# Differential attention with query blocks outside and heads inside, and the output projection of finished tiles inside the attention loop

## The chip, the cores and the metric

One Trainium2 chip, eight cores, each with its own engines: PE (TensorE, matmuls), PEld (its weight loads), DVE (VectorE), ACT (ScalarE), POOL (GpSimd) and SP (SyncE, which here only issues DMAs). All eight cores run the same program, one sequence of the batch each, and don't talk to one another. The metric is the device time in microseconds of the slowest core, as a median over runs. TensorE's clock has two levels, 1.2 and 2.4 GHz; the profile shows the granted clock as a share of the upper one.

## The reference

One layer over x of shape (8, 2048, 1024): RMSNorm, one input projection to seven parts of 512 columns, and two branches on the same normalised input. Branch A (GLU, depthwise convolution of width 31, LayerNorm, swish, pointwise projection, gate) is not touched here. Branch B is differential attention with 4 heads; q and k have two halves of 64 columns per head, v has 128:

```python
s1 = einsum(q1, k1) * 64**-0.5;  s2 = einsum(q2, k2) * 64**-0.5
w = softmax(s1) - lam * softmax(s2)
o = einsum(w, v)                                  # per head, 128 columns
y_b = rmsnorm(o, head_g) * (1 - lam_init) * silu(b_gate)
x = x + concat([y_a, y_b]) @ w_out                # 1024 x 1024
return rmsnorm(x, final_norm_g)
```

## The kernel before

A core holds one sequence of 2048 rows, as 16 tiles of 128. Each engine runs its own list of instructions in order, and semaphores tie the lists together (`wait_ge`, `then_inc`); the order of all work is written out by hand. What comes before the attention (projection, rotary, convolution, pointwise projection) ends at about 277 us and is the same after the change.

**Attention loop.** 32 rounds; a round is one head and 256 queries, head outside and query block inside (`h, q8 = r // 8, r % 8`). A round has 8 chunks of two key tiles (`NP` = 8, `g` counts chunks, 256 in all). Per chunk PE computes the scores of both softmax halves (`scores`, L289, four matmuls into two of the four banks of `PA`), ACT takes the exponential of all 1024 columns (L410) into one of three `Eb` buffers, and PE multiplies them with the values (`pv`, L303, eight matmuls of 129 columns; the 129th column of `Vg` is one, so it sums the weights). PE's order is scores of chunk g+2, then values of chunk g; the scores wait until the exponential of chunk g has read its banks (L294). The values accumulate in `PB`, which holds two sets of two banks, used in turn by round (`st = r % 2`); a round's first values wait for the drain of two rounds before (L309).

**Drain.** At the end of a round DVE (`drain`, L553) reads the accumulators: a reciprocal, a product with lambda, and three combining instructions that write `at_o`. After every second round POOL squares (`square`, L697), DVE sums (L577), POOL makes the factors (`tail`, L703, L706), DVE scales by the head's gain (`head_norm`, L584) and POOL multiplies with the gate into `yb` (L709).

**Output.** SP transposes `yb` into the upper half of `yT` by DMA (`transpose_yb`, L765), by groups of four tiles that are finished when the last head has reached them. After the loop PE runs `out_tile` (L331) for 16 tiles, 16 matmuls each; DVE adds the residual (L606), ACT makes the row factor (`fin`, L413), DVE scales with the final gain `fgB` (L611), SP stores the tile. The last tile is split in halves (L620 to L636). The residual rows `xr` are loaded on SP's queue: six at about 264 us, seven from 277 us, then `fgB` (L763, waited for by DVE at L615 behind the loop), and three after the last scores. `wout` is loaded on POOL's queue (L692).

Of the kernel before, what the change touches and what calls it, by code (L numbers as in the profile page):

```python
# [6 lines left out]
F32 = mybir.dt.float32  # L7
# [21 lines left out]
NG_ITERS = 32 * NP  # L29


def build():
# [81 lines left out]
    junk5, _ = sb("junk5", [128, D], BF16, at=Z_at + 38912)  # L114
    xr_at = ([Z_at + 4096 * i for i in range(4)] + [Z_at + 30720, Z_at + 34816, W_at, W_at + 4096, Wc_at, Wc_at + 4096]
             + [u2_at + 4096 * i for i in range(3)] + [QT_at + 4096 * i for i in range(3)])
    xr = [sb("xr%d" % t, [128, D], F32, at=xr_at[t])[0] for t in range(NT)]

    PA = nc.alloc_psum_tensor("PA", [128, 4, 512], F32)
    PB = nc.alloc_psum_tensor("PB", [128, 4, 512], F32)  # L120
    PBb = PB[:].bitcast(BF16)

# [9 lines left out]
    d_xq = [sem("d_xq%d" % i) for i in range(3)]  # L132
# [10 lines left out]
    d_yq = [sem("d_yq%d" % i) for i in range(4)]  # L143
# [16 lines left out]
    ov = out.rearrange("(b p j) d -> j b p d", j=NPH, p=128)  # L160
    SLAB_VALUE = [16, 16, 16, 32, 32, 32, 48]
# [3 lines left out]
    def prog_pe():  # L165
# [123 lines left out]
        def scores(g):  # L289
            r, p = g // NP, g % NP  # L290
            h, q8 = r // 8, r % 8
            if g >= 2:
                pe.wait_ge(s_e, g - 1)
            for kp in range(2):  # L294
                kt = 2 * p + kp
                for j in range(2):
                    ins = pe.matmul(PA[:, 2 * (g % 2) + j, kp * 256:(kp + 1) * 256],  # L297
                                    lhsT=KT[64 * j:64 * j + 64, h, kt * 128:(kt + 1) * 128],
                                    rhs=QT[64 * j:64 * j + 64, h, q8 * 256:(q8 + 1) * 256], start=True, stop=True,
                                    skip_group_check=True)  # L300
            ins.then_inc(s_sc, 1)

        def pv(g):  # L303
            r, p = g // NP, g % NP
# [6 lines left out]
            for kp in range(2):  # L311
                kt = 2 * p + kp
                for j in range(2):
# [17 lines left out]
        def out_tile(t):  # L331
            acc, a = (PB if t % 4 >= 2 else PA), t % 2 * 2
            pe.wait_ge(d_yq[t // 4], 64)
            if t == 0:
                pe.wait_ge(d_wout, 16)
                pe.wait_ge(s_e, NG_ITERS)
            if t in (2, 3):
                pe.wait_ge(s_dr, 145 + 5 * t)
            if t >= 4:
                pe.wait_ge(s_res, t - 3)  # L340
            for hf in range(2):
                for ft in range(8):
                    ins = pe.matmul(acc[:, a + hf, :], lhsT=yT[:, ft, t * 128:(t + 1) * 128],  # L343
                                    rhs=wout[:, ft, hf * 512:(hf + 1) * 512], start=(ft == 0), stop=(ft == 7))
                if hf == 0 and t == NT - 1:
                    ins.then_inc(s_po, 1)
            ins.then_inc(s_po, 1)

        for t in range(NT):
            out_tile(t)  # L350


    def prog_act():
# [52 lines left out]
        for g in range(NG_ITERS):  # L406
            act.wait_ge(s_sc, g + 1)
            if g >= 3:
                act.wait_ge(s_pv, g - 2)  # L409
            act.activation(out=Eb[:, g % 3, :, :], in_=PA[:, 2 * (g % 2):2 * (g % 2) + 2, :], func=AF.Exp,  # L410
                           scale=0.125).then_inc(s_e, 1)

        def fin(t):  # L413
            act.wait_ge(s_res, t + 1)
# [29 lines left out]
        for t in range(NT - 1):  # L444
            fin(t)
# [427 lines left out]
```

## Time and profile before

| | us |
|---|---|
| median of 3 runs | 581.39 |
| lowest and highest run | 579.48, 582.44 |
| profiled execution, its span (slowest core, 6) | 579.7 |
| spans of the eight cores | 574.6 to 579.7 |
| exponentials, first to last start | 278.0 to 515.6 |
| DVE's first output residual to the end | 523.8 to 579.7 |

The profile is one execution. Times are microseconds from the start of the span. The stretches give busy time per engine and the number of instructions, then the granted clock, the DMA engines' share and their rate. In the timeline consecutive instructions of one kind are merged into a row, with idle time before them in brackets. Shares of the span: PE 95%, ACT 60%, DVE 45%, POOL 26%.

### The profile page before, as it was taken

What the parts mean: (1) busy time and instruction counts of PE and PEld (TensorE: products, weight loads), DVE (VectorE), ACT (ScalarE), POOL (GpSimd) and SP (SyncE); (2) the same over time, 40 slices, a digit from 0 to 9 for tenths busy, and PEclk for the clock granted to TensorE, in tenths of its full rate; (3) what the DMA queues carried; (4) which work ended last, traced back from release to release, by engine and by line L of the source; (5) the groups of instructions that cost most, each with busy time, mean ns of one, the idle gap of its engine ahead of it and who ended that gap; (6) DMA issues with size and microseconds to landing.
All of it is one profiled execution on the core that took longest, in us unless ns stands there. A gap on an engine that the chain in (4) does not pass through costs nothing.

```text
span 579.7 us, 12937 instructions; the slowest of 8 cores (574.6 to 579.7 us)
## 1 busy us (share of the span) xinstructions
PE 547.9 (95%) x4754; PEld 297.9 (51%) x4784; DVE 260.3 (45%) x475; ACT 346.6 (60%) x461; POOL 152.2 (26%) x164
## 2 busy tenths in 40 slices
PE   0799999999999999999989999999999999999995
PEld 0355444444444444444556666666666666664442
DVE  1477121353357896595323332222233333337766
ACT  2464211221100022692879999999999999964444
POOL 2232000046667876000012222222222222221000
PEclk9999999999999999999989999999999999999998
DMA  8976946150307358005891000000000001144334
GB/s 162 283 246 103 213 107 110 36 92 1 74 0 158 85 89 107 0 1 167 181 231 80 3 1 2 2 3 3 1 2 3 1 3 38 38 139 154 146 145 181
DMA packets 25052, 49.15 MB, mean 85 GB/s; under 512 B 11936, under 2 KB 16160, under 8 KB 23712
## 3 DMA queue, kind: packets, MB, share of 16 engines
q1 hardware_dynamic: 21440, 36.73, 21.0%
q0 software_dynamic: 3264, 11.54, 12.9%
q8 instruction: 40, 0.66, 0.5%
q14 instruction: 20, 0.16, 0.1%
q10 hardware_dynamic: 288, 0.07, 0.1%
HBM read 43.07 MB, written 8.39 MB: 89 GB/s over the span
## 4 chain that ended last, share of the span: by engine, by line
PE 55%; ACT 34%; issue 6%; DMA 3%; DVE 1%; ACTq 1%; POOL 0%; DVEq 0%; POOLq 0%
ACT Eb L410 33%; PE PA L196 24%; PE PA L203 10%; PE PA L343 5%; PE PB L241 5%; PE PB L343 4%; DMA wsl<-w_in 3%; PE PB L315 2%; PE PA L284 1%; PE PB L284 1%; PE PA L297 1%; PE PB L173 1%; ACTq L409 1%; PE PB L247 1%; PE PB L249 0%
## 5 line engine op out<-in xcount | busy, mean ns | idle before, releaser
L410 ACT ACTIVATE Eb<-PA 128x1024 bf16<-128x1024 f32 x256 | 235.6, 1119 | 15.3 <-PE PA L297 15.1
L315 PE MATMUL PB<-Vg,Eb 128*128 128x129 bf16 x2048 | 161.6, 222 | 2.2 <-issue 1.9
L315 PEld LDWEIGHTS PB<-Vg,Eb 128*128 128x128 bf16 x2048 | 117.0, 98 | 56.5 <-issue 56.4
L196 PE MATMUL PA<-hT,wsl 128*128 128x512 bf16 x628 | 137.7, 379 | 0.6
L297 PE MATMUL PA<-QT,KT 64*128 64x256 bf16 x1024 | 101.3, 272 | 1.5 <-ACT Eb L410 1.1
L196 PEld LDWEIGHTS PA<-hT,wsl 128*128 128x128 bf16 x640 | 62.6, 98 | 75.7 <-issue 0.4
L203 PE MATMUL PA<-wsl,hT 128*128 128x512 bf16 x241 | 57.3, 387 | 5.3 <-DMA wsl<-w_in 3.6
L562 DVE RECIPROCAL small<-PB 128x4 f32<-128x4 f32 x32 | 5.8, 183 | 117.6 <-PE PB L315 117.6
L697 POOL TENSOR_TENSOR at_t<-at_o 128x512 f32<-128x512 f32 x16 | 16.6, 1039 | 152.3 <-DVE at_o L570 152.3
L297 PEld LDWEIGHTS PA<-QT,KT 64*128 64x128 bf16 x1024 | 36.4, 93 | 30.3 <-issue 3.4
L387 ACT ACTIVATE csq<-cT 128x512 bf16<-128x512 f32 x16 | 10.1, 630 | 58.8 <-DVE cT L529 57.0
L203 PEld LDWEIGHTS PA<-wsl,hT 128*128 128x128 bf16 x248 | 23.7, 99 | 33.1 <-issue 8.1
L681 POOL TENSOR_TENSOR yt<-rA 128x512 bf16<-128x512 f32 x16 | 29.2, 1826 | 29.2 <-DVE rB L520 26.7
L377 ACT ACTIVATE thb<-PA 128x512 f32<-128x512 f32 x16 | 9.6, 597 | 44.0 <-PE PA L196 44.0
L241 PE MATMUL PB<-u,Wc 128*128 128x512 bf16 x141 | 33.3, 379 | 0.6 <-DVE cT L529 0.3
L415 ACT ACTIVATE junk<-xr 128x1024 bf16<-128x1024 f32 x15 | 15.8, 1056 | 29.5 <-DVE xr L606 29.5
L381 ACT ACTIVATE sga<-PA 128x512 bf16<-128x512 f32 x16 | 9.4, 597 | 40.0 <-PE PA L196 39.9
L681 POOL TENSOR_TENSOR yt<-rB 128x512 bf16<-128x512 f32 x16 | 30.8, 1923 | 0.0
L492 DVE SCALAR_TENSOR_TENSOR uT<-thb,PA 128x512 bf16<-128x512 f32 x16 | 11.0, 688 | 43.9 <-PE PA L196 41.1
L584 DVE SCALAR_TENSOR_TENSOR at_o<-at_o,small,hgB 128x128 f32<-128x128 f32 x64 | 18.2, 348 | 25.9 <-POOL small L706 25.9
L343 PE MATMUL PB<-wout,hT 128*128 128x512 bf16 x125 | 28.1, 379 | 0.2
L343 PE MATMUL PA<-wout,hT 128*128 128x512 bf16 x125 | 28.0, 379 | 0.2
(90 smaller groups left out, 487.4 us busy)
## 6 DMA issues: line engine op xcount, KB each, us to landing
xf<-x SPq DMA_DIRECT2D x16, 512.0 KB, 20.5
xr<-x SPq DMA_DIRECT2D x16, 512.0 KB, 9.6
out<-xr SPq DMA_DIRECT2D x15, 512.0 KB, 2.6
wsl<-w_in POOLq DMA_DIRECT2D x7, 1024.0 KB, 11.7
u<-uT SPq DMA_DIRECT2D x32, 64.0 KB, 4.0
QT<-yt SPq DMA_DIRECT2D x16, 128.0 KB, 5.9
KT<-yt SPq DMA_DIRECT2D x16, 128.0 KB, 2.3
wpw<-w_pw POOLq DMA_DIRECT2D x4, 512.0 KB, 7.0
```

The costliest lines, as they stand in the source:

```text
L196: ins = pe.matmul(PA[:, g % 4, :], lhsT=wsl[:, slot, dt, col * 128:(col + 1) * 128], rhs=hT[:, dt, tc * 512:(tc + 1) * 512], start=(dt == ...
L203: ins = pe.matmul(PA[:, g % 4, :], lhsT=hT[:, dt, tt * 128:(tt + 1) * 128], rhs=wsl[:, slot, dt, :], start=(dt == 0), stop=(dt == 7))
L241: ins = pe.matmul(PB[:, g % 2, :], lhsT=Wc[:, g % 4, b, :], rhs=u2[:, g, b:b + TAU], start=(b == 0), stop=(b == NBL - 1))
L284: ins = pe.matmul(acc[:, j, :], lhsT=wpw[32 * j:32 * j + 32, g, et * 128:(et + 1) * 128], rhs=sT[32 * j:32 * j + 32, g, :], start=(g == 0) ...
L297: ins = pe.matmul(PA[:, 2 * (g % 2) + j, kp * 256:(kp + 1) * 256], lhsT=KT[64 * j:64 * j + 64, h, kt * 128:(kt + 1) * 128], rhs=QT[64 * j: ...
L315: ins = pe.matmul(PB[:, 2 * st + q2, j * 256:j * 256 + 129], lhsT=Eb[:, g % 3, j, kp * 256 + q2 * 128:kp * 256 + (q2 + 1) * 128], rhs=Vg[: ...
L343: ins = pe.matmul(acc[:, a + hf, :], lhsT=yT[:, ft, t * 128:(t + 1) * 128], rhs=wout[:, ft, hf * 512:(hf + 1) * 512], start=(ft == 0), sto ...
L410: act.activation(out=Eb[:, g % 3, :, :], in_=PA[:, 2 * (g % 2):2 * (g % 2) + 2, :], func=AF.Exp, scale=0.125).then_inc(s_e, 1)
L415: act.activation(out=junk5[:], in_=xr[t][:], func=AF.Square, accum_out=small[:, SS5 + t:SS5 + t + 1]).then_inc(s_f, 1)
L584: ins = dve.scalar_tensor_tensor(out=at_o[:, rb, i, :], in0=at_o[:, rb, i, :], scalar=small[:, RSA + 4 * rb + i:RSA + 4 * rb + i + 1], in1 ...
L681: pool.tensor_tensor(out=o, in0=i0, in1=i1, op=op).then_inc(s_add, 1)
L697: pool.tensor_tensor(out=at_t[:, rb, :, :], in0=at_o[:, rb, :, :], in1=at_o[:, rb, :, :], op=ALU.mult).then_inc(s_sq, 1)
```

## The change

The loops are turned: a round is still one head and 256 queries, but the four heads of a query block now follow one another (`h = r % 4`, `q8 = r // 4`), so that two tiles are finished after every four rounds. From the boundary ahead of round 6 on, PE runs one half output tile (`out_group`, eight matmuls into bank 6 or 7) between the scores and the first values of the round: 26 half tiles in the loop, the last six behind it. DVE adds its residual in the same round and makes the sum of squares itself (`row_squares`), POOL the factor (`row_factor`), DVE scales (`final_norm`). SP transposes two tiles every four rounds, stores a tile every two rounds and loads five residual tiles into buffers that stores have freed. The value accumulators have one set of two banks (4 and 5); DVE copies it to `ob` at a round's end and the next round's first values wait for that copy. The exponentials have four chunks of buffer instead of three, and the values signal every key tile. DVE's wait for `fgB` stands ahead of the first drain. Residual loads ahead of `fgB`: eleven instead of thirteen.

```diff
+        def scores(c):
+            r = c // NP
+            h, q8 = r % 4, r // 4
+            if c >= 2:
+                pe.wait_ge(s_e, c - 1)
+            for i in range(4):
+                kp, j = i // 2, i % 2
+                kt = c % NP * 2 + kp
+                ins = pe.matmul(PS[:, 2 * (c % 2) + j, kp * 256:(kp + 1) * 256],
+                                lhsT=KT[64 * j:64 * j + 64, h, kt * 128:(kt + 1) * 128],
+                                rhs=QT[64 * j:64 * j + 64, h, q8 * 256:(q8 + 1) * 256], start=True, stop=True,
+                                skip_group_check=True)
+            ins.then_inc(s_sc, 1)
...
+        def pv(u):
+            c, kp = u // 2, u % 2
+            r, kt = u // NT, u % NT
+            h = r % 4
+            if u == 0:
+                pe.wait_ge(s_ya, 14)
+            if kt == 0 and r > 0:
+                pe.wait_ge(s_dc, r)
+            if kp == 0:
+                pe.wait_ge(s_e, c + 1)
+            for j in range(2):
+                e = 2 * c % NE + j
+                for q2 in range(2):
+                    lo = kp * 256 + q2 * 128
+                    ins = pe.matmul(PV[:, q2, j * 256:j * 256 + 129], lhsT=Eb[:, e, lo:lo + 128],
+                                    rhs=Vg[:, kt, h, 0:129], start=(kt == 0 and j == 0), stop=(kt == NT - 1),
                                     skip_group_check=True)
-            ins.then_inc(s_sc, 1)
-
-        def pv(g):
-            r, p = g // NP, g % NP
-            h, st = r // 8, r % 2
-            if p == 0 and r < 2:
-                pe.wait_ge(s_ya, 14 + 2 * r)
-            if p == 0 and r >= 2:
-                pe.wait_ge(s_dr, 5 * (r - 1))
-            pe.wait_ge(s_e, g + 1)
-            for kp in range(2):
-                kt = 2 * p + kp
-                for j in range(2):
-                    for q2 in range(2):
-                        ins = pe.matmul(PB[:, 2 * st + q2, j * 256:j * 256 + 129],
-                                        lhsT=Eb[:, g % 3, j, kp * 256 + q2 * 128:kp * 256 + (q2 + 1) * 128],
-                                        rhs=Vg[:, kt, h, 0:129], start=(kt == 0 and j == 0), stop=(kt == NT - 1),
-                                        skip_group_check=True)
             ins.then_inc(s_pv, 1)
...
+        def out_group(k):
+            t, hf = k // 2, k % 2
+            bank = out_bank(k)
+            if k == 0:
+                pe.wait_ge(d_wout, 16)
+                pe.wait_ge(s_ya, 16)
+            if k % 4 == 0 and k < 28:
+                pe.wait_ge(d_yq[t // 2], 32)
+            if k in (28, 30):
+                pe.wait_ge(d_yq[t - 7], 16)
+            if 2 <= k < 28:
+                pe.wait_ge(s_res, k - 1)
+            for ft in range(8):
+                ins = pe.matmul(PS[:, bank, :], lhsT=yT[:, ft, t * 128:(t + 1) * 128],
+                                rhs=wout[:, ft, hf * 512:(hf + 1) * 512], start=(ft == 0), stop=(ft == 7),
+                                skip_group_check=True)
+            ins.then_inc(s_po, 1)
...
-        for g in range(NG_ITERS):
-            if g + 2 < NG_ITERS:
-                scores(g + 2)
-            pv(g)
...
+        for c in range(NCH):
+            if c + 2 < NCH:
+                scores(c + 2)
+            for u in range(2 * c, 2 * c + 2):
+                if u % NT == 0 and u // NT >= FIRST_OUT:
+                    out_group(u // NT - FIRST_OUT)
+                pv(u)
+        for k in range(NR - FIRST_OUT, 2 * NT):
+            out_group(k)
...
+            if 2 * c + 2 > NE:
+                act.wait_ge(s_pv, 2 * c + 2 - NE)
+            act.activation(out=Eb[:, 2 * c % NE:2 * c % NE + 2, :], in_=PS[:, 2 * (c % 2):2 * (c % 2) + 2, :],
+                           func=AF.Exp, scale=0.125).then_inc(s_e, 1)
...
+        act.wait_ge(s_ssq, 13)
+        fin(13)
+        fin(14)
         fin_last()
...
-            dve.wait_ge(s_pv, 8 * r + 8)
+            dve.wait_ge(s_pv, NT * (r + 1))
+            if r > 0:
+                dve.wait_ge(s_dr, 5 * r)
+            dve.tensor_copy(out=ob[:, :, :, 0:129],
+                            in_=PV[:].rearrange("p b (j c) -> p b j c", j=2)[:, :, :, 0:129]).then_inc(s_dc, 1)
             if hh == 0 and sr >= 2:
                 dve.wait_ge(s_tail, sr - 1)
-            dve.reciprocal(out=zr, in_=Ov[:, :, :, 128]).then_inc(s_dr, 1)
+            dve.wait_ge(s_dc, r + 1)
+            dve.reciprocal(out=zr, in_=ob[:, :, :, 128]).then_inc(s_dr, 1)
...
+        def residual(k):
+            t, hf = k // 2, k % 2
+            dve.wait_ge(s_po, k + 1)
+            if k == 0:
+                dve.wait_ge(d_xr, 16 * NXR)
+            if t >= NXR and hf == 0:
+                dve.wait_ge(d_xq[t - NXR], 16)
+            part = xr[t][:, hf * 512:(hf + 1) * 512]
+            dve.tensor_tensor(out=part, in0=PS[:, out_bank(k), :], in1=part,
+                              op=ALU.add).then_inc(s_res, 1)
+
+        def row_squares(t):
+            dve.wait_ge(s_res, 2 * t + 2)
+            if t > 0:
+                dve.wait_ge(s_ssq, t)
+            dve.scalar_tensor_tensor(out=junk5[:], in0=xr[t][:], scalar=1.0, in1=xr[t][:], op0=ALU.mult,
+                                     op1=ALU.mult, accum_out=small[:, SS5 + t:SS5 + t + 1]).then_inc(s_ssq, 1)
+
+        def final_norm(t):
+            if t < 13:
+                dve.wait_ge(s_frs, 2 * t + 2)
+            else:
+                dve.wait_ge(s_f, 3 * (t - 13) + 3)
+            dve.scalar_tensor_tensor(out=xr[t][:], in0=xr[t][:], scalar=small[:, RS5 + t:RS5 + t + 1], in1=fgB[:],
+                                     op0=ALU.mult, op1=ALU.mult).then_inc(s_out, 1)
+
         dve.wait_ge(s_sil, NGR)
-        for r in range(32):
+        dve.wait_ge(d_fg, 16)
+        for r in range(NR):
             drain(r)
+            k = r + 1 - FIRST_OUT
+            if 0 <= k < NR - FIRST_OUT:
+                residual(k)
+                if k % 2 == 1:
+                    row_squares(k // 2)
+                elif k >= 2:
+                    final_norm(k // 2 - 1)
...
-        residual(0)
-        dve.wait_ge(d_fg, 16)
...
+        final_norm(12)
+        for t in (13, 14):
+            residual(2 * t)
+            residual(2 * t + 1)
+            if t == 14:
+                final_norm(13)
         last = NT - 1
-        dve.wait_ge(s_po, NT)
-        dve.wait_ge(d_xq[2], 16)
-        dve.tensor_tensor(out=xr[last][:, 0:512], in0=acc_of(last)[:, 0, :], in1=xr[last][:, 0:512],
-                          op=ALU.add).then_inc(s_res, 1)
-        final_norm(last - 1)
-        dve.wait_ge(s_po, NT + 1)
-        dve.tensor_tensor(out=xr[last][:, 512:1024], in0=acc_of(last)[:, 1, :], in1=xr[last][:, 512:1024],
-                          op=ALU.add).then_inc(s_res, 1)
+        residual(2 * last)
+        final_norm(14)
+        residual(2 * last + 1)
...
+        def row_factor(t):
+            pool.wait_ge(s_ssq, t + 1)
+            pool.tensor_scalar(out=small[:, LN5 + t:LN5 + t + 1], in0=small[:, SS5 + t:SS5 + t + 1], scalar1=1.0 / D,
+                               scalar2=EPS, op0=ALU.mult, op1=ALU.add).then_inc(s_frs, 1)
+            pool.wait_ge(s_frs, 2 * t + 1)
+            pool.tensor_tensor(out=small[:, RS5 + t:RS5 + t + 1], in0=small[:, LN5 + t:LN5 + t + 1],
+                               in1=small[:, MHALF:MHALF + 1], op=ALU.pow).then_inc(s_frs, 1)
...
-        for t in range(6, 13):
+        for t in range(6, NXR):
             load_xr(t, d_xr)
         sp.dma_start(out=fgB[:], in_=fin_g.partition_broadcast(128)).then_inc(d_fg, 16)
...
+        for b in range(5, 33):
+            if b % 4 == 1 and b < 32:
+                q = (b - 5) // 4
+                sp.wait_ge(s_tail, 2 * q + 2)
+                for t in range(2 * q, 2 * q + 2):
+                    transpose_yb(t, d_yq[q])
+            if b % 2 == 0 and b >= 8:
+                t = (b - 8) // 2
+                store(t)
+                if 1 <= t <= NT - NXR:
+                    reload(t - 1)
+        sp.wait_ge(s_tail, 16)
+        transpose_yb(14, d_yq[7])
+        transpose_yb(15, d_yq[8])
+        for t in range(13, NT - 1):
+            store(t)
```

## Rows read from the trace of the kernel before

**Rows 1.** Three stretches: busy us of each engine, clock, DMA.

```profile
core 6: us, PE busy (x) PEld busy (x) DVE busy (x) ACT busy (x) POOL busy (x), PEclk, DMA share, GB/s
380.00:400.00 20.00, 20.00 (x265) 13.07 (x264) 4.52 (x15) 20.00 (x23) 3.40 (x4) 1.00 0.01 2
294.00:296.00 2.00, 2.00 (x19) 1.39 (x18) 0.00 (x0) 1.27 (x2) 0.00 (x0) 0.50 1.05 174
304.00:306.00 2.00, 2.00 (x29) 1.33 (x28) 1.02 (x5) 2.00 (x3) 1.16 (x1) 1.00 1.01 412
```

**Rows 2.** The exponentials, line 410: count, duration min/median/max, first and last start.

```profile
L410 ACT ACTIVATE Eb<-PA x256: 1017/1138/1141, 278.0 to 515.6; 128x1024 bf16<-128x1024 f32 x128
```

**Rows 3.** The chain of waits around 291 us: start, us, what.

```profile
290.96 1.87 issue
...
293.53 0.54 PE PA L297 x4
294.07 0.98 PE PB L315 x8
```

**Rows 4.** Timeline of PE and ACT: start, us, engine, line, what [idle before].

```profile
287.00 0.63 PE L315 MATMUL PB<-Vg,Eb 128*128 128x129 bf16 x8
290.89 1.14 ACT L410 ACTIVATE Eb<-PA 128x1024 bf16<-128x1024 f32 x1
...
295.75 1.02 ACT L410 ACTIVATE Eb<-PA 128x1024 bf16<-128x1024 f32 x1 [0.50 <-PE PA L297]
296.50 0.39 PE L297 MATMUL PA<-QT,KT 64*128 64x256 bf16 x4
296.82 0.63 PE L315 MATMUL PB<-Vg,Eb 128*128 128x129 bf16 x8
297.05 5.60 ACT L410 ACTIVATE Eb<-PA 128x1024 bf16<-128x1024 f32 x6 [0.27 <-PE PA L297]
297.38 0.39 PE L297 MATMUL PA<-QT,KT 64*128 64x256 bf16 x4
```

**Rows 5.** Timeline of a round's boundary in the loop.

```profile
398.88 7.71 ACT L410 ACTIVATE Eb<-PA 128x1024 bf16<-128x1024 f32 x8
...
400.16 0.39 PE L297 MATMUL PA<-QT,KT 64*128 64x256 bf16 x4
400.30 0.18 DVE L562 RECIPROCAL small<-PB 128x4 f32<-128x4 f32 x1 [5.71 <-PE PB L315]
400.49 0.63 PE L315 MATMUL PB<-Vg,Eb 128*128 128x129 bf16 x8
```

**Rows 6.** Timeline behind the loop.

```profile
516.89 0.61 PE L315 MATMUL PB<-Vg,Eb 128*128 128x129 bf16 x8 [0.30 <-ACT Eb L410]
...
525.27 5.12 SPq L767 DMA_TRANSPOSE hT<-yb  x4
...
531.15 7.07 PE L343 MATMUL PA<-wout,hT 128*128 128x512 bf16 x32
...
538.06 7.07 PE L343 MATMUL PB<-wout,hT 128*128 128x512 bf16 x31
...
569.48 1.22 DVE L606 TENSOR_TENSOR xr<-PB,xr 128x1024 f32<-128x1024 f32 x1 [1.03 <-PE PB L343]
...
572.64 1.28 DVE L611 SCALAR_TENSOR_TENSOR xr<-xr,small,fgB 128x1024 f32<-128x1024 f32 x1
...
573.84 0.68 DVE L626 TENSOR_TENSOR xr<-PB,xr 128x512 f32<-128x512 f32 x1
```

**Rows 7.** SP's issues ahead of the gain, and the gain's landing, line 763.

```profile
264.45 18.25 SPq L745 DMA_DIRECT2D xr<-x  x13
282.75 0.59 SPq L763 DMA_DIRECT2D fgB<-fin_g  x1
...
DMA to landing us min/median/max: 25.9/25.9/25.9
```

**Rows 8.** Landing of the transposes, line 767.

```profile
DMA to landing us min/median/max: 2.3/2.4/4.3
```

More of the change, by code:

```diff
@@ L28 @@
 NP = NT // 2
-NG_ITERS = 32 * NP
+NR = 32
+NU = NR * NT
+NE = 8
+NCH = NU // 2
+FIRST_OUT = 6
+NXR = 11
 def build():
@@ L113, in build @@
     fgB, _ = sb("fgB", [128, D], F32, at=u2_at + 12288)
[L114 to L121, printed above, removed]
+    junk5, _ = sb("junk5", [128, D], BF16, at=Z_at + 36928)
+    xr_at = ([Z_at + 4096 * i for i in range(4)] + [Wc_at, Wc_at + 4096, W_at, W_at + 4096]
+             + [u2_at + 4096 * i for i in range(3)])
+    xr = [sb("xr%d" % t, [128, D], F32, at=xr_at[t % NXR])[0] for t in range(NT)]
+    PS = nc.alloc_psum_tensor("PS", [128, 8, 512], F32)
+    PA = PS[:, 0:4, :]
+    PB = PS[:, 4:8, :]
+    PBb = PS[:].bitcast(BF16)[:, 4:8, :]
+    PV = PS[:, 4:6, :]
     pe, act, dve, pool, sp = nc.tensor, nc.scalar, nc.vector, nc.gpsimd, nc.sync
@@ L131, in build @@
     d_xr, d_o = sem("d_xr"), sem("d_out")
-    d_xq = [sem("d_xq%d" % i) for i in range(3)]
+    d_xq = [sem("d_xq%d" % i) for i in range(NT - NXR)]
+    d_ot = [sem("d_ot%d" % i) for i in range(NT - NXR)]
     s_xtp, s_pj, s_cm, s_sm, s_pw, s_sc, s_pv, s_po = [
@@ L142, in build @@
     s_nrm = sem("dve_headnorm")
-    d_yq = [sem("d_yq%d" % i) for i in range(4)]
+    d_yq = [sem("d_yq%d" % i) for i in range(9)]
+    s_dc, s_ssq, s_frs = sem("dve_free"), sem("dve_ssq"), sem("pool_frs")
     s_mem, s_rs, s_add, s_cb, s_sq, s_hrs, s_tail = [
@@ L160, in build, with out_bank @@
     ov = out.rearrange("(b p j) d -> j b p d", j=NPH, p=128)
+    def out_bank(k):
+        return 6 + k % 2 if k < 28 else k - 28
     SLAB_VALUE = [16, 16, 16, 32, 32, 32, 48]
@@ L609, in final_norm @@
-        def final_norm(t):
-            dve.wait_ge(s_f, 3 * t + 3)
-            dve.scalar_tensor_tensor(out=xr[t][:], in0=xr[t][:], scalar=small[:, RS5 + t:RS5 + t + 1], in1=fgB[:],
-                                     op0=ALU.mult, op1=ALU.mult).then_inc(s_out, 1)
-        residual(0)
-        dve.wait_ge(d_fg, 16)
-        for t in range(1, NT - 1):
-            residual(t)
-            final_norm(t - 1)
-        last = NT - 1
-        dve.wait_ge(s_po, NT)
-        dve.wait_ge(d_xq[2], 16)
@@ L760, in prog_sp, with transpose_yb, store, reload @@
         sp.wait_ge(s_pw, 4)
-        for t in range(6, 13):
+        for t in range(6, NXR):
             load_xr(t, d_xr)
         sp.dma_start(out=fgB[:], in_=fin_g.partition_broadcast(128)).then_inc(d_fg, 16)
-        def transpose_yb(qc):
-            sp.wait_ge(s_tail, 13 + qc)
-            for t in range(4 * qc, 4 * qc + 4):
-                sp.dma_start_transpose(out=yT[:, 4:8, t * 128:(t + 1) * 128], in_=yb[:, t, :]).then_inc(d_yq[qc], 16)
-        for qc in range(3):
-            transpose_yb(qc)
-        sp.wait_ge(s_sc, NG_ITERS)
-        for t in range(13, NT):
-            load_xr(t, d_xq[t - 13])
-        transpose_yb(3)
-        for t in range(NT - 1):
-            sp.wait_ge(s_out, t + 1)
-            sp.dma_start(out=ov[t // 4, t % 4], in_=xr[t][:]).then_inc(d_o, 16)
+        def transpose_yb(t, done):
+            sp.dma_start_transpose(out=yT[:, 4:8, t * 128:(t + 1) * 128], in_=yb[:, t, :]).then_inc(done, 16)
+        def store(t):
+            sp.wait_ge(s_out, t + 1)
+            sp.dma_start(out=ov[t // 4, t % 4], in_=xr[t][:]).then_inc(d_ot[t] if t < NT - NXR else d_o, 16)
+        def reload(t):
+            sp.wait_ge(d_ot[t], 16)
+            load_xr(NXR + t, d_xq[t])
+        for b in range(5, 33):
[14 more added lines that the diff above has]
+            store(t)
         ol = ov[3, 3]
```

89 lines of the change are left out of this document (24 added, 65 removed).

## The prediction

> **What bounds the kernel now.** I read the stretches first. In the attention loop (278 to 518 us) TensorE and ScalarE are both shown busy all the time, with the DMA engines idle in the middle of it [rows 1]. The reader is to see that busy shares cannot say which of the two has room, so the next view is the list of the exponentials: 256 of them, the first at 278.0 and the last at 515.6 us, 1.02 us each after a wait and 1.14 when queued [rows 2]. One stall in TensorE's value products (1.87 us, then a stretch at half clock [rows 3]) delayed them early on, by 3.3 us as worked out below. Without it the pace is (237.6 - 3.3)/255 = 0.92 us per chunk (two key tiles of one head and 256 queries).
>
> The stall shows what TensorE can do when it is behind and waits for nobody. The scores that start at 297.38 reuse the banks of the exponential that began at 295.75 and ended at 296.77, so they had been free for 0.6 us; yet the step from scores to values is 0.32 us and from values to the next scores 0.56 [rows 4]. So TensorE's own pace is 0.88 us per chunk against ScalarE's 0.92: each chunk leaves TensorE 0.04 us, a round of eight chunks 0.3 us. In steady state the scores start 0.14 us after the exponential that frees their banks (398.88 + 1.14 = 400.02, scores at 400.16) and the values 0.33 us later [rows 5]. The loop is bound by ScalarE with TensorE right behind it.
>
> After the loop TensorE is the bound: 32 output matmuls go from 531.15 to the next one's start at 538.06, 0.216 us each, so 1.73 us for a half tile of eight [rows 6]. From the last value product (516.89 + 0.61 = 517.5 us, called T) to the end of the span are 62.2 us, 55.3 of them those 256 matmuls.
>
> **The sum's base.** The span is 579.7 us; the runs' median is 581.4, so 1.7 us are added at the end.
>
> **Part 1: 26 half tiles move into the loop.** Take the end of exponential c as 0 at a round's boundary. Scores c+2 start at 0.14; the output group is queued behind them and starts at 0.47; its eight matmuls put the values of chunk c to 2.20 and scores c+3 to 2.20 + 0.56 = 2.76. An exponential that waits for scores starts 0.55 us after them (296.50 to 297.05 [rows 4]), so at 3.31. Without the group scores c+3 start at 1.06 and their exponential is recorded at 1.61; its 1.14 instead of 1.02 us [rows 2] is 0.12 of queueing, so it really works from 1.73. The delay is 1.58 us. Scores are only two chunks ahead of the exponentials, so ScalarE runs dry behind the group, and the deeper buffer for exponentials (four chunks in place of three) doesn't change it, as it stands behind the bound. Nothing catches up later: from there ScalarE goes at 0.92 again. Bounds: at best the group also eats the 0.3 us that a round leaves TensorE, 1.73 - 0.28 = 1.45; at worst it passes whole, 1.73. 26 x 1.58 = 41.1 us (37.7 to 45.0).
>
> A rule of the Trainium skill speaks against this: its page Perfetto Trace Analysis, in Identifying the Most-Contended Engine, says that matmul busy time is a bad measure of TensorE's headroom and that the busy share of weight loads is a good one. Here that share is 13.07 of 20 us [rows 1]; by it a third of each round would be free, more than the 1.73 us, and this term would be near zero. The paces in [rows 4] speak against the rule for this loop; it stands below as a rival.
>
> **Part 2: one value accumulator set, copied out.** The first values of a round now wait for the copy of the round before. The nearest row for 516 elements from PSUM is the 512-element residual, 0.68 us; VectorE starts its first drain instruction 0.28 us after the exponential's end (400.30 against 400.02) [rows 5, 6]. So the values may start at 0.28 + 0.68 + 0.10 = 1.06 instead of 0.47. With an output group ahead of them (from boundary 6 on) that lies under its 1.73 us. Boundaries 2 to 5 have no cover: 0.59 late, less 0.16 of slack, 0.43 each, 1.7 us (0 to 4). In covered rounds VectorE has copy and drain (to 2.4), residual (3.1), squares or final scaling (1.28, to 4.4 [rows 6]), then head norm until about 8 of 8.9 us; a copy that is late by a microsecond still lies under the group.
>
> **Part 3: the final gain is awaited ahead of the first drain.** VectorE's wait for the gain's load (fgB) moves from behind the loop to ahead of round 0's drain. Queued behind it on VectorE are that drain and its copy; the values of round 1 wait for the copy, scores stop two chunks later, and ScalarE stops. The load is issued on SP's queue at 282.75 behind 13 residual loads and lands 25.9 us later, at 308.65 [rows 7]; round 0 is done by 287.0, when round 1's values start [rows 4]. The old order had nobody wait for this load until behind the loop. The change puts two loads fewer ahead of it: 1.05 MB at the 412 GB/s shown at 304 us [rows 1] is 2.5 us, so it lands at about 306.1. Copy to 306.9, values at 307.0: 20.0 us late. Then comes the clock: after the 1.87 us stall TensorE's granted clock showed 0.50 [rows 1], its 1.2 GHz level, with chunks of 0.54 + 0.98 = 1.52 us [rows 3] for the 3.7 us up to 296.50; here as much, 3.7 x (1 - 0.92/1.52) = 1.5 us, less 0.1 of queue. The old stall falls inside the wait and is gone: exponentials went from 290.89 to 297.05 for three chunks [rows 4], 6.16 - 2.76 = 3.4, less the 0.1 caught up after it, so 3.3 us back. Net 20.0 + 1.4 - 3.3 = 18.1 us. Bounds: 15 (two loads fewer save 5 us, as they share the engines with the output weights) to 21 (they save nothing).
>
> **Part 4: the tail.** Only six half tiles stay behind the loop. Tile 13's two run to T + 3.5. Tile 14 needs the last round's chain. Before, its transposes were issued at 525.27, T + 7.8 [rows 6]; the copy adds 0.7. SP now also has the store of tile 12 ahead of them, released by a scaling of 1.28 us right after the last head norm, at the same moment as the chain: 0.4 us of issue. So issue at T + 8.9; a transpose lands in 2.4 us, 4.3 at most [rows 8]; with the store's traffic beside it I take 2.9: T + 11.8. TensorE has then been idle for over 8 us, and I charge one stretch at the lower clock, 1.8 us. Four groups: 6.9 + 1.8, ending at T + 20.5. Tile 14's residual starts at T + 17.2; before, the gap from there to the last half residual was 569.48 to 573.84 [rows 6]; with the halves in the new order it is about 4.0, and from the last residual to the end 5.9. T + 27.1, against 62.2: 35.1 us saved (33 to 38).
>
> **Sum.** 579.7 + 41.1 + 1.7 + 18.1 - 35.1 = 605.5 us of span, with the 1.7 us about 607 us: slower by 4.4%. What else moves costs nothing. In-loop transposes: a tile's rows are gated about 9.3 us after its last round's end (head norm until 8, then POOL), issue and landing take 1.3 + 2.4 [rows 6, 8], so 13 us, and the group that needs them stands two rounds, 17.8 us, behind that end; 4.8 us are spare, and each microsecond beyond them would hold PE once per four rounds. SP's stores wait for scalings that come earlier in the same rounds than its transposes. The squares go to VectorE and the factors to POOL, busy 4.5 and 3.4 of 20 us [rows 1]. The second signal per chunk on TensorE has no row: nothing up to the 0.04 us of slack that hides it; I take nothing.
>
> **Rivals.** *A: TensorE takes the groups in its gaps.* If weight loads and scores overlapped so that a round had 1.7 us free, the 41.1 us would go: 566 us, faster. It decides the sign from a delay per group of 0.59 us (581.4 = 607.2 - 26 x 0.99). For it: the shown gaps between weight loads. Against: the 0.88 us pace while nobody held TensorE, and an in-order queue with two chunks of scores. What the Trainium skill's page named above says of the weight loads would come to this. Chance 0.06.
> *B: the gain's load doesn't hold the loop,* since it comes in before the residual loads queued ahead of it have finished. Then 607.2 - 18.1 = 589. For it: the queue is spread over 16 engines. Against: its 25.9 us, and DMA engines still full at 304 us [rows 1, 7]. Chance 0.12.
> *C: in-loop DMA starves TensorE's instructions,* as at 290.96 when the DMA engines were full. 18 stores and reloads in the loop, four of them meeting such a 3.3 us stall: 13 us, 620. For it: that stall. Against: 15 stores beside TensorE after the loop without one. Chance 0.08.
>
> **How the numbers follow.** My forecast has 0.70, its own range 598 to 613 from the bounds above (a few of them together); 0.04 is left for what I don't see. The range of 588 to 616 takes in most of B. Within 0.5% (578.5 to 584.3) is about what a measurement of this kernel can tell from no change: faster is A, 0.06; same 0.03, where A takes half; slower 0.91.
>
> **What the profile after would show.** VectorE's first drain and the second round's values at about 306 us, and ScalarE idle for some 18 us before that, with a stretch at 0.50 clock behind it. From the seventh round on an idle time of ScalarE of about 1.6 us per round, 26 times, and rounds of 8.9 us; without it I am wrong on part 1. About 8 us without matmuls before tile 14. I would be wrong altogether if the gain came in before 290 us and ScalarE had no idle time at the boundaries.

## The result and the profile after

The changed kernel takes 607.41 us (median of 4 runs, 607.31 to 607.49); the kernel before took 581.37 us on the same chip (4 runs, 579.48 to 582.44). The ratio is 1.045, with a 95% interval of 1.0428 to 1.0473. The profiled execution of after spans 606.4 us on its slowest core, 26.7 us more than before. In some executions the four cores of one die were granted a lower clock and took longer; times and ratios here leave these executions out, and where a chip gave no others, the cores of its other die are compared.

First the exponentials (count, duration min/median/max, first and last start), the line that answers to [rows 2].

```profile
L426 ACT ACTIVATE Eb<-PS x256: 1017/1042/1130, 277.7 to 577.2; 128x1024 bf16<-128x1024 f32 x128
```

They take 299.5 us from the first to the last, 61.9 more than before. The waits of the whole span (who waits for what: us, times, longest) say where ScalarE stood idle.

```profile
ACT Eb L426 <- PE PS L310: 73.0, 34, 20.3
DVE ob L578 <- DMA fgB<-fin_g: 25.4, 1, 25.4
PE PS L330 <- DVE ob L578: 23.0, 5, 19.9
PE PS L348 <- DMA hT<-yb: 8.6, 1, 8.6
```

The longest wait of each of the first three is one event, which the chain of waits shows from its cause on (start, us, what).

```profile
280.61 24.73 DMA fgB<-fin_g
...
305.50 0.70 DVE ob L578
306.21 0.24 issue
306.45 1.03 PE PS L330 x8
307.47 0.54 PE PS L310 x4
308.01 0.98 PE PS L330 x8
```

The gain's load is issued at 280.61 and lands 24.7 us later. VectorE's first copy starts at 305.50 and TensorE's values of the second round at 306.45, which started at 287.00 before [rows 4]. Behind the wait the chunks take 0.54 + 0.98 us, as in [rows 3], and the stretches (busy us and count of PE, PEld, DVE, ACT, POOL, then the granted clock, DMA share, GB/s) show TensorE at the lower of its two levels, 1.2 GHz, until about 311 us. The fourth stretch is to be compared with [rows 1]; the last is from the tail.

```profile
306.00:308.00 2.00, 1.55 (x13) 0.98 (x14) 1.55 (x6) 0.00 (x0) 0.00 (x0) 0.50 0.00 0
308.00:310.00 2.00, 2.00 (x20) 1.39 (x19) 0.00 (x0) 1.33 (x2) 0.00 (x0) 0.50 0.00 0
310.00:312.00 2.00, 2.00 (x22) 1.08 (x21) 0.00 (x0) 1.50 (x2) 0.00 (x0) 0.71 0.00 0
380.00:400.00 20.00, 20.00 (x240) 12.28 (x239) 9.92 (x22) 17.16 (x20) 4.14 (x6) 1.00 0.17 55
588.00:591.00 3.00, 0.00 (x0) 0.00 (x0) 0.67 (x2) 1.55 (x4) 0.48 (x1) 0.50 0.63 219
```

From 380 to 400 us TensorE is shown busy all the time, as before, but ScalarE only 17.16 of 20 us: it now waits for TensorE once per round. The timeline of one round says why; it answers to [rows 5].

```profile
383.02 0.39 PE L310 MATMUL PS<-QT,KT 64*128 64x256 bf16 x4
383.24 0.69 DVE L578 COPY ob<-PS 128x516 f32<-128x516 f32 x1 [4.54 <-PE PS L330]
...
383.35 1.90 PE L348 MATMUL PS<-wout,hT 128*128 128x512 bf16 x8
...
385.09 0.62 PE L330 MATMUL PS<-Vg,Eb 128*128 128x129 bf16 x8
...
385.64 0.39 PE L310 MATMUL PS<-QT,KT 64*128 64x256 bf16 x4
...
386.12 1.75 DVE L633 SCALAR_TENSOR_TENSOR xr<-xr,small,fgB 128x1024 f32<-128x1024 f32 x1
386.19 7.60 ACT L426 ACTIVATE Eb<-PS 128x1024 bf16<-128x1024 f32 x8 [1.47 <-PE PS L310]
...
392.15 0.70 DVE L578 COPY ob<-PS 128x516 f32<-128x516 f32 x1 [0.94 <-PE PS L330]
```

The scores come at 383.02, the output group at 383.35, the values only at 385.09 and the next scores at 385.64; ScalarE is idle for 1.47 us and then works through eight chunks. The next scores follow every 0.88 us at first and every 0.92 us at the round's end, where ScalarE sets the pace again. The copies of successive rounds stand at 383.24, 392.15 and 401.06: 8.91 us per round, and all but a few of the 26 rounds take that long, on every core. Last the tail, which answers to [rows 6].

```profile
578.40 0.61 PE L330 MATMUL PS<-Vg,Eb 128*128 128x129 bf16 x8 [0.30 <-ACT Eb L426]
...
578.85 3.62 PE L348 MATMUL PS<-wout,hT 128*128 128x512 bf16 x16
...
586.19 1.28 DVE L633 SCALAR_TENSOR_TENSOR xr<-xr,small,fgB 128x1024 f32<-128x1024 f32 x1
586.41 2.07 POOL L741 TENSOR_TENSOR yb<-at_o,Gt 128x512 bf16<-128x512 f32 x1 [1.39 <-DVE at_o L605]
...
588.55 2.54 SPq L812 DMA_TRANSPOSE hT<-yb  x2
...
591.11 8.71 PE L348 MATMUL PS<-wout,hT 128*128 128x512 bf16 x32 [8.65 <-DMA hT<-yb]
```

T, the end of the last value product, is 578.40 + 0.61 = 579.0; the span ends 27.4 us later instead of 62.2. The two half tiles left with inputs of their own are done at T + 3.5, and then TensorE waits 8.65 us for the last tiles' transposes.

### The profile page after: what moved, and what is told of

The parts are those of the page before. It is cut to its first block, busy times and chain, and to the rows that moved or that the text cites. A ratio compares the mean times of both kernels' runs of the same rounds, so it can differ in the third digit from the quotient of the medians.

```text
span 606.4 us, 13119 instructions; the slowest of 8 cores (602.5 to 606.4 us)
## 1 busy us (share of the span) xinstructions
PE 547.5 (90%) x4784; PEld 294.8 (49%) x4784; DVE 303.2 (50%) x548; ACT 329.6 (54%) x409; POOL 163.1 (27%) x190
## 4 chain that ended last, share of the span: by engine, by line
PE 85%; DMA 7%; ACT 2%; DVE 2%; issue 2%; POOL 1%; SPq 1%; DVEq 0%; ACTq 0%; POOLq 0%
PE PS L209 23%; PE PS L330 22%; PE PS L310 13%; PE PS L216 9%; PE PS L348 9%; PE PS L254 5%; DMA fgB<-fin_g 4%; DMA wsl<-w_in 3%; PE PS L297 2%; ACT Eb L426 1%; PE PS L186 1%; DVE ob L578 1%; SPq L791 1%; PE PS L260 0%; PE PS L262 0%
## 5 line engine op out<-in xcount | busy, mean ns | idle before, releaser
L426 ACT ACTIVATE Eb<-PS 128x1024 bf16<-128x1024 f32 x256 | 238.7, 1048 | 73.3 <-PE PS L310 73.0
L330 PE MATMUL PS<-Vg,Eb 128*128 128x129 bf16 x2048 | 161.4, 222 | 23.3 <-DVE ob L578 23.0
L330 PEld LDWEIGHTS PS<-Vg,Eb 128*128 128x128 bf16 x2048 | 119.4, 98 | 78.5 <-issue 72.3
L209 PE MATMUL PS<-hT,wsl 128*128 128x512 bf16 x640 | 138.3, 379 | 0.0
L310 PE MATMUL PS<-QT,KT 64*128 64x256 bf16 x1024 | 101.2, 274 | 1.3 <-ACT Eb L426 1.1
L209 PEld LDWEIGHTS PS<-hT,wsl 128*128 128x128 bf16 x640 | 62.6, 98 | 75.5
L348 PE MATMUL PS<-wout,hT 128*128 128x512 bf16 x256 | 61.7, 388 | 8.6 <-DMA hT<-yb 8.6
L216 PE MATMUL PS<-wsl,hT 128*128 128x512 bf16 x248 | 58.3, 389 | 4.6 <-DMA wsl<-w_in 3.2
L310 PEld LDWEIGHTS PS<-QT,KT 64*128 64x128 bf16 x1024 | 32.5, 94 | 29.5 <-issue 2.9
L254 PE MATMUL PS<-u,Wc 128*128 128x512 bf16 x144 | 33.4, 379 | 0.3 <-DVE cT L546 0.3
```

Of the source, the lines that this page charges most:

```text
L209: ins = pe.matmul(PA[:, g % 4, :], lhsT=wsl[:, slot, dt, col * 128:(col + 1) * 128], rhs=hT[:, dt, tc * 512:(tc + 1) * 512], start=(dt == ...
L216: ins = pe.matmul(PA[:, g % 4, :], lhsT=hT[:, dt, tt * 128:(tt + 1) * 128], rhs=wsl[:, slot, dt, :], start=(dt == 0), stop=(dt == 7))
L254: ins = pe.matmul(PB[:, g % 2, :], lhsT=Wc[:, g % 4, b, :], rhs=u2[:, g, b:b + TAU], start=(b == 0), stop=(b == NBL - 1))
L310: ins = pe.matmul(PS[:, 2 * (c % 2) + j, kp * 256:(kp + 1) * 256], lhsT=KT[64 * j:64 * j + 64, h, kt * 128:(kt + 1) * 128], rhs=QT[64 * j: ...
L330: ins = pe.matmul(PV[:, q2, j * 256:j * 256 + 129], lhsT=Eb[:, e, lo:lo + 128], rhs=Vg[:, kt, h, 0:129], start=(kt == 0 and j == 0), stop= ...
L348: ins = pe.matmul(PS[:, bank, :], lhsT=yT[:, ft, t * 128:(t + 1) * 128], rhs=wout[:, ft, hf * 512:(hf + 1) * 512], start=(ft == 0), stop=( ...
```

## The experiments

The theory was the prediction's sum: the gain's wait costs about 18 us, each half tile in the loop nearly as much as it saves behind it, an uncovered copy about half a microsecond, and the tail gives back 35. The rivals were that the wait is harmless (B), that TensorE has room for the groups if they are placed better (A), and that in-loop transfers starve TensorE (C). Edits are against the changed kernel unless said otherwise. The runs stand on three chips: experiments 1, 3, 4 and 5 on one (kernel before 583.29 us, 17 runs), 2, 8 and the second run of 6 on another (583.46 us, 15 runs), the first run of 6 and 7 on a third. Kernels of different chips are compared by their ratios.

**1. The gain awaited late.** VectorE's wait goes to the first final scaling; the load stays where it is.

```diff
         def final_norm(t):
+            if t == 0:
+                dve.wait_ge(d_fg, 16)
...
-        dve.wait_ge(d_fg, 16)
         for r in range(NR):
```

> The changed kernel with one edit: the wait for the final gain stands ahead of the first final scaling (in the eighth round) instead of ahead of the first drain. Theory (the gain's load holds the first drain, its copy and so the loop): the 20 us idle time of ScalarE at 287 to 308 us is gone, a stall of TensorE of some 2 to 3 us while the DMA engines are full may come back as in the kernel before, and the time falls by about 18 us, 607.4 to 589. Rival (the full DMA engines hold TensorE there by themselves, through its instructions, and the gain's wait only stands where the time is lost): 600 or more.

Measured: 593.11 us, ratio 1.0157 (1.0122 to 1.0192), which is 2.8% or some 17 us below the changed kernel's 1.045. The wait is the largest net cost, and rival B falls. The exponentials now go from 281.2 to 561.9 us, 280.7 instead of 299.5. Not all of the 19.9 us is won, since the stall that the wait had swallowed is back, in this timeline of PE and ACT. What ends it the profile does not show ("issue"):

```profile
296.19 0.51 PE L330 MATMUL PS<-Vg,Eb 128*128 128x129 bf16 x6 [1.58 <-issue]
...
297.18 3.77 ACT L426 ACTIVATE Eb<-PS 128x1024 bf16<-128x1024 f32 x4 [1.52 <-PE PS L310]
```

The same run shows the rounds that have no output group yet, and so the price of the copy by itself:

```profile
308.06 0.70 DVE L578 COPY ob<-PS 128x516 f32<-128x516 f32 x1 [1.42 <-PE PS L330]
...
315.85 0.40 PE L310 MATMUL PS<-QT,KT 64*128 64x256 bf16 x4
316.07 0.70 DVE L578 COPY ob<-PS 128x516 f32<-128x516 f32 x1 [5.49 <-PE PS L330]
...
317.01 0.61 PE L330 MATMUL PS<-Vg,Eb 128*128 128x129 bf16 x8 [0.77 <-DVE ob L578]
```

The values wait for the copy: they start 1.16 us behind the scores (315.85 to 317.01) instead of 0.33 [rows 5]. The round takes 316.07 - 308.06 = 8.01 us where eight chunks of 0.92 would take 7.35: 0.66 us per uncovered boundary.

**2. The gain loaded first.** The wait stays ahead of the first drain; the load goes ahead of the five residual loads from line 807 on.

```diff
+        sp.dma_start(out=fgB[:], in_=fin_g.partition_broadcast(128)).then_inc(d_fg, 16)
         for t in range(6, NXR):
             load_xr(t, d_xr)
-        sp.dma_start(out=fgB[:], in_=fin_g.partition_broadcast(128)).then_inc(d_fg, 16)
```

> The changed kernel with one edit on SP's queue: the final gain's load goes ahead of the five residual loads that follow the pointwise projection, instead of behind them; the wait stays ahead of the first drain. Theory (the load is late because it stands behind residual loads in its queue): it lands some 5 us after its issue at 277 us, before the first drain, and the time falls as in e1_gain_late, 2.9%, to a ratio of 1.016. Rival (the load is slow by itself, or the DMA engines are full whatever the order): lands after 300 us and stays at 1.045.

Measured: 592.99 us, ratio 1.0155 (1.0127 to 1.0183), the same as experiment 1. Landing, from the view of the load's line:

```profile
DMA to landing us min/median/max: 6.5/6.5/6.5
```

6.5 us instead of 24.7, issued at 279.8, so it is there at 286.3, before the first drain. What costs 18 us is thus neither the wait nor the load alone, but a wait that stands behind a queue: removing either end of the pair gives the same time.

**3. The early wait put into the kernel before.** One part of the change alone; the wait behind the loop goes.

```diff
         dve.wait_ge(s_sil, NGR)
+        dve.wait_ge(d_fg, 16)
         for r in range(32):
```

> The kernel before with one edit: the wait for the final gain ahead of the first drain. Theory: the load lands at about 308.7 us as in the profile before, drain 0 ends at about 310.3; with two accumulator sets it is the third round's values that wait, which began at 297.7: 12.7 us, and about 1.5 us for the lower clock behind it, so 581.4 + 14 = 595. Rival (the wait is hidden by the second accumulator set): 581. A second one (the gain's load is late only in the changed kernel): also 581.

Measured: 598.73 us, ratio 1.0255 (1.0228 to 1.0282), or 14.9 us. With two accumulator sets one round more can be done before TensorE stops:

```profile
312.31 0.18 DVE L562 RECIPROCAL small<-PB 128x4 f32<-128x4 f32 x1 [28.11 <-DMA fgB<-fin_g]
...
314.12 1.02 PE L315 MATMUL PB<-Vg,Eb 128*128 128x129 bf16 x8 [12.05 <-DVE small L562]
```

The load comes even later here (312 us, behind thirteen residuals), yet TensorE waits 12.05 us rather than 19.9: with the second set one more round passes ahead of the stop. So the wait's place and the single set cost more together than the wait does alone.

**4. The groups spread over the round** (on top of experiment 1). One of the eight output matmuls goes ahead of each chunk's values; residual, squares and store follow one round later.

```diff
+            if c // NP >= FIRST_OUT:
+                out_group(c // NP - FIRST_OUT, [c % NP])
             for u in range(2 * c, 2 * c + 2):
-                if u % NT == 0 and u // NT >= FIRST_OUT:
-                    out_group(u // NT - FIRST_OUT)
                 pv(u)
```

> As e1_gain_late, but each half output tile is spread over its round: one of its eight matmuls between the scores and the values of each of the eight chunks, instead of all eight at the boundary. Theory (TensorE itself has only 0.04 us per chunk free): a chunk takes 0.88 + 0.216 = 1.10 us, a round 8.8 instead of 8.9, so about 3 us less than e1_gain_late, 586. Rival (TensorE has room, and only the block of eight in an in-order queue makes ScalarE run dry): rounds go back to about 7.4 us, some 40 us less than e1_gain_late, 549.

Measured: 607.26 us, ratio 1.0393 (1.036 to 1.0426), 2.3% or 14 us slower than experiment 1. Both expectations missed. The timeline of a chunk and of the boundary behind it:

```profile
384.11 0.39 PE L310 MATMUL PS<-QT,KT 64*128 64x256 bf16 x4
...
384.44 0.39 PE L350 MATMUL PS<-wout,hT 128*128 128x512 bf16 x1
...
384.67 0.62 PE L330 MATMUL PS<-Vg,Eb 128*128 128x129 bf16 x8
...
385.21 0.39 PE L310 MATMUL PS<-QT,KT 64*128 64x256 bf16 x4
...
389.86 0.70 DVE L581 COPY ob<-PS 128x516 f32<-128x516 f32 x1 [5.29 <-PE PS L330]
389.94 0.39 PE L350 MATMUL PS<-wout,hT 128*128 128x512 bf16 x1
...
390.81 0.61 PE L330 MATMUL PS<-Vg,Eb 128*128 128x129 bf16 x8 [0.48 <-DVE ob L581]
...
399.29 0.69 DVE L581 COPY ob<-PS 128x516 f32<-128x516 f32 x1 [1.08 <-PE PS L330]
```

A chunk takes 385.21 - 384.11 = 1.10 us, which is TensorE's 0.88 plus one matmul of 0.22: no gap takes it in. That part was as the theory had it, and it settles rival A: TensorE has no room, however the group is placed. What the theory overlooked is that the group at the boundary also hides the copy. With one matmul in front the values start 0.87 us behind that matmul (389.94 to 390.81) instead of the 0.23 of a chunk without a copy (384.44 to 384.67), so 0.64 late, and as TensorE is then the bound nothing makes up for it: rounds of 399.29 - 389.86 = 9.43 instead of 8.91, and 26 x 0.52 = 13.5 of the 14 us measured. The busy share of weight loads in this loop is 11.35 of 20 us. The Trainium skill (Perfetto Trace Analysis, Identifying the Most-Contended Engine) names that share, beside the share of peak arithmetic, as a measure of TensorE's headroom; by the share of weight loads alone, as the prediction weighed it, over 40% would be free. For this loop the measurement decides, and it is none.

**5. Fewer groups in the loop** (on top of experiment 1). 20 half tiles in the loop and 12 behind it, with eight banks for those.

```diff
-FIRST_OUT = 6
+FIRST_OUT = 12
+NIN = (NR - FIRST_OUT) // 2
...
-        return 6 + k % 2 if k < 28 else k - 28
+        return 6 + k % 2 if k < 2 * NIN else [6, 7, 0, 1, 2, 3, 4, 5][(k - 2 * NIN) % 8]
```

> As e1_gain_late, but the output groups begin at round 12 instead of 6: 20 half tiles in the loop, 12 behind it, where eight of them lie beside the chain of the last two tiles (which keeps TensorE busy there). Theory: six groups fewer in the loop save 6 x 1.5 = 9 us, six more boundaries without cover cost 6 x 0.4 = 2.5 us, and the tail stays at about 27 us, as its new matmuls replace 8.6 us of waiting and the lower clock: 582 to 583, 6.5 us less than e1_gain_late. Rival (groups in the loop cost nothing or little): the same time as e1_gain_late or more.

Measured: 585.57 us, ratio 1.0047 (1.0025 to 1.0069), 1.1% or 6.4 us below experiment 1. The tail:

```profile
557.35 0.61 PE L331 MATMUL PS<-Vg,Eb 128*128 128x129 bf16 x8 [0.30 <-ACT Eb L431]
...
557.80 22.00 PE L353 MATMUL PS<-wout,hT 128*128 128x512 bf16 x96
```

96 matmuls go in one row of 22 us without a wait, and the span ends 27.8 us after the last value product, against 27.4 with 48 matmuls. Six half tiles more behind the loop cost the tail 0.4 us, since they run where TensorE had stood for 8.65 us.

**6. Two value sets as long as the output banks are idle** (on top of experiment 5). Up to the first group, banks 6 and 7 serve as the second set, so that values wait for the copy of two rounds before.

```diff
+    def acc_set(r):
+        return r % 2 if r < FIRST_OUT - 1 else 0
...
-                pe.wait_ge(s_dc, r)
+                pe.wait_ge(s_dc, r - 1 if r < FIRST_OUT - 1 else r)
```

> As e4_fewer, but the rounds before the first output group use the two idle output banks as a second value accumulator set in turn, so that a round's first values wait for the copy of two rounds before. Theory (a boundary without an output group costs 0.4 to 0.7 us because the copy has no cover; the trace of e1_gain_late shows 8.0 us for such a round instead of 7.35): ten of eleven boundaries are freed, 4 to 6.5 us less than e4_fewer, ratio to the kernel before 0.994 to 0.998. Rival (ScalarE's queue covers the copy): the same ratio as e4_fewer, 1.005.

On the first chip only the cores of one die can be compared: medians of about 574 us, against 579 for the kernel before. The same kernel on another chip:

> The kernel of e5_two_sets again, on another chip, as one die was disturbed in all its runs. On the die that was not, it was about 0.7% faster than the kernel before. Theory: ratio 0.992 to 0.997. Rival (only a different die): 1.0 or more.

Measured there: 579.8 us, ratio 0.9939 (0.9915 to 0.9963). That is 1.1% or 6.3 us below experiment 5, some 0.6 us for each of the ten boundaries, and 0.6% below the kernel before. VectorE's copies in the rounds without a group:

```profile
308.10 0.69 DVE L588 COPY ob<-PS 128x516 f32<-128x516 f32 x1
...
315.43 0.69 DVE L588 COPY ob<-PS 128x516 f32<-128x516 f32 x1 [4.80 <-PE PS L336]
```

315.43 - 308.10 = 7.33 us, where experiment 1 had 8.01: the uncovered copy is confirmed as the cause.

**7. The group cut between boundary and chunks** (on top of experiment 6). Three matmuls at the boundary, to hide the copy, and one in each of the next five chunks; residual, squares and store follow one round later, as in experiment 4.

```diff
+            if c // NP >= FIRST_OUT and c % NP < 6:
+                out_group(c // NP - FIRST_OUT, [[0, 1, 2], [3], [4], [5], [6], [7]][c % NP])
```

> As e5_two_sets, but each half output tile is split: three of its matmuls at the round's boundary, just enough to cover the copy (0.65 us), and one in each of the next five chunks. Theory (e2_spread lost 0.65 us per round because the copy had no cover, not because spreading costs TensorE anything; TensorE's own pace then gives a round of 8 x 0.88 + 1.73 = 8.8 instead of 8.9 us): 2 to 3 us less than e5_two_sets, ratio 0.990 to 0.994. Rival (spreading itself costs, by switching TensorE between shapes in every chunk): slower than e5_two_sets by several us, above 1.0.

On the chip of experiment 6's first run, and on the same four cores: about 579 us, 5 us slower than experiment 6 where 2 to 3 us faster was expected. A miss:

```profile
415.60 0.69 DVE L591 COPY ob<-PS 128x516 f32<-128x516 f32 x1 [0.64 <-PE PS L336]
415.69 0.82 PE L360 MATMUL PS<-wout,hT 128*128 128x512 bf16 x3
...
416.55 0.61 PE L336 MATMUL PS<-Vg,Eb 128*128 128x129 bf16 x8
...
424.61 0.70 DVE L591 COPY ob<-PS 128x516 f32<-128x516 f32 x1 [4.85 <-PE PS L336]
```

Three matmuls are 0.65 us, and the values start 0.86 us behind the first of them (415.69 to 416.55): some 0.2 us are spent waiting for the copy. The round is 9.01 us where experiment 6 has 8.91, 2 us over the 20 rounds, and the tail is 0.8 us longer. The rest of the 5 us stands ahead of the first group, where both kernels do the same work; in the profiled executions TensorE's early stall there is 0.5 to 3.0 us on these cores, in experiment 6 at most 0.8. The cut does not explain that part.

**8. The same cut with four at the boundary** and one in each of four chunks.

```diff
-            if c // NP >= FIRST_OUT and c % NP < 6:
-                out_group(c // NP - FIRST_OUT, [[0, 1, 2], [3], [4], [5], [6], [7]][c % NP])
+            if c // NP >= FIRST_OUT and c % NP < 5:
+                out_group(c // NP - FIRST_OUT, [[0, 1, 2, 3], [4], [5], [6], [7]][c % NP])
```

> As e6_split, with four matmuls of the half tile at the boundary and one in each of the next four chunks. In the trace of e6_split a round took 9.01 us: chunks of 1.10 and 0.88 us as TensorE's pace says, and 0.22 us at the boundary because the values still waited for the copy behind three matmuls. Theory: the fourth matmul covers that, a round takes 8.8 us against 8.9 with the whole block, so 2 us less than e5b_two_sets and 4 us less than e6_split. Rival (splitting costs TensorE by itself): slower than e5b_two_sets again.

Measured: 579.25 us, ratio 0.9927 (0.9899 to 0.9954), which can't be told from experiment 6 beside it. The rounds themselves came out as expected:

```profile
390.72 0.70 DVE L591 COPY ob<-PS 128x516 f32<-128x516 f32 x1 [5.84 <-PE PS L336]
390.80 1.04 PE L360 MATMUL PS<-wout,hT 128*128 128x512 bf16 x4
...
391.67 0.62 PE L336 MATMUL PS<-Vg,Eb 128*128 128x129 bf16 x8
...
399.51 0.69 DVE L591 COPY ob<-PS 128x516 f32<-128x516 f32 x1 [0.44 <-PE PS L336]
```

The values follow the four matmuls after 0.87 us, four times 0.22, without waiting for the copy, and the round is 399.51 - 390.72 = 8.79 us. Most of the covered rounds take that, on every core; the longest, 9.18 us, is one whose copy starts 0.59 us behind the scores instead of 0.24. From the 13th copy to the last experiment 6 takes 169.2 us and this run 167.2, on every core: the 2 us are there, so splitting by itself costs TensorE nothing. The tail gives part of them back. It takes 27.9 to 28.1 us behind the last value product instead of 27.0 to 27.3, and VectorE has the squares of a tile to make there that experiment 6 makes in the loop. That this is what lengthens it was not tried.

## Why the prediction was right, point by point

The forecast was about 607 us and the time is 607.41; the mechanism was the one predicted. That the two meet so closely is partly luck: the span came 0.9 us longer than summed (606.4 against 605.5), and the 1.7 us added between span and median were 1.0 here. By its terms:

**Part 1, the groups in the loop, was right.** Predicted 1.58 us for each of 26 and rounds of 8.9 us; measured 8.91 - 7.35 = 1.56 us, 40.6 in all, with ScalarE idle for 1.3 to 1.5 us per round where about 1.6 was forecast. The reason holds as well: TensorE's own pace of 0.88 us per chunk was read from the few chunks after a stall in which it waited for nobody, and experiment 4 measured that pace as 1.10 - 0.22. Experiment 8 gives it again: 8 x 0.88 + 1.73 = 8.77, measured 8.79.

**Part 2, the single set, is the term that was mis-sized.** 0.43 us per uncovered boundary was predicted and 0.66 measured, so 2.6 us and not 1.7 over four. The prediction let the copy start at the drain's old place, 0.14 us behind the scores [rows 5], and put 0.10 us between the copy's end and the values, for which it showed no row. In experiment 1 the copy starts 0.22 us behind the scores, and the values start 0.24 us behind its end (316.07 + 0.70 to 317.01); the chain above has the same 0.24 as "issue" behind the copy. So the values are 1.16 - 0.33 = 0.83 us late instead of 0.59, and the round gives 0.17 of that back, as forecast (0.16). By itself that is 0.9 us here, but the same step is what experiments 4 and 7 missed, where the copy lost its cover in all later rounds: a matmul time equal to the copy's does not cover it.

**Part 3, the gain's wait.** Landing at 306.1 was predicted and 305.3 measured; the values' start at 307.0, measured 306.45, so 19.4 us late instead of 20.0. The slow chunks lasted longer than taken: from 306.45 to the first scores at the full pace at 311.62, 5.2 us rather than 3.7, which at 1.52 instead of 0.92 us per chunk is 2.0 us and not 1.4. Taking TensorE's idle time of 19.9 us, the clock's 2.0, and the old stall's 3.3 back, the step is 18.6 us. What is left of the loop's 61.9 us after 40.6 and 2.6 is 18.7, and 18.1 was predicted. Experiments 1 and 2 gave some 17 us for its removal.

**Part 4, the tail.** T + 27.1 was predicted and 27.4 measured: 34.8 saved. The transposes were issued at T + 9.5 instead of T + 8.9: POOL's gate product took 2.07 us where it takes 1.16 in the loop, while VectorE's final scaling ran beside it from 586.19 to 587.47 (see the last section). The four groups took the 8.7 us predicted, with the lower clock in them.

**The rivals.** A fell with experiment 4, B with experiments 1 and 2. C did not occur: behind the gain's the one wait of TensorE for a transfer is the tail's 8.65 us, in the rounds with groups TensorE has no stall, and the loop's 61.9 us are accounted for without it.

**Where the time went.** A half tile costs 1.56 us in the loop and 1.73 behind it, so moving 26 of them wins 26 x 0.17 = 4.4 us. Taking them from the tail bares the last round's chain: 8.65 us without work and 1.8 at the lower clock. The copies cost 2.6 and the gain's wait 18.7. 18.7 + 2.6 + 8.65 + 1.8 - 4.4 = 27.4 us, where the spans differ by 26.7. The experiments took the items back one by one: the wait (some 17 us); the bare tail (6.4, the net of 6 x 1.56 = 9.4 us less in the loop and some 4 us more for six uncovered copies, with the tail about as long as before); the copies (6.3, over ten boundaries), until the kernel stood 0.6% under the one before.

## What to carry to other kernels

Work that is moved into a loop whose in-order engine keeps pace with the bound costs nearly its full duration there; read that engine's own pace from the chunks just behind a stall, where it waits for nobody, before calling its gaps room. A wait that is moved up drags along everything queued behind it and what waits for that: either it stays late, or its load goes to the head of the queue. Leave enough independent work behind a loop to cover the last iteration's chain, and give each copy that frees a buffer some work to hide behind.

## What the runs showed of the hardware that was not expected

POOL and VectorE hold each other up. The gate product started at 586.41 while VectorE's scaling ran until 587.47, and ended at 588.48, 1.01 us after it: nearly its whole 1.16 us lay behind the scaling. In the tail of the kernel before, the same product ran at 524.04 beside VectorE's residual, which has one of its two inputs in PSUM, and took its 1.16 us. Inside the loop it goes the other way round: the scaling at 386.12 takes 1.75 us instead of 1.28 where a POOL product of 1.04 us had begun at 385.74. The Trainium skill's page SBUF — State Buffer, section "SBUF: two separate sides", describes it: an operation of VectorE with two inputs from SBUF and one of POOL that reads SBUF share a port pair, and the one that starts first holds it for its whole instruction. The rows agree: by it the product would have ended at 587.47 + 1.16 = 588.63 (588.48 measured), and the scaling at 385.74 + 1.04 + 1.28 = 388.06 (387.87 measured).

The clock's answer to a stall is not the same for stalls of like length. The 1.58 us in experiment 1 was followed by chunks at the full pace, with a granted clock of 1.00; the 1.87 us in the kernel before by 3.7 us of slow chunks at 0.50 [rows 1, 3, 4], and the 19.9 us of the changed kernel by 5.2 us of them.

The stall itself has a fixed place. On cores 0, 5 and 7 of experiment 6's second run it begins 4.14 us behind the start of VectorE's first copy, after two of the eight value matmuls of one chunk, and lasts 2.67, 3.57 and 3.57 us; on cores 2 and 4 there is none, and these two are the fastest of that execution (573.7 and 573.5 of up to 579.8 us). What causes the stall stays open.
